# Channel mix of a hybrid encoder: token sums on VectorE instead of GpSimd, and another order of weights, sums and block additions

### What is the reference?

```python
h = x @ w_in                       # its last 3*1024 columns are gate_pre
...
gates = split(sigmoid(gate_pre), 3)
merged = gates[0] * (branches[0] @ w_branch[0])
for i in range(1, 3):
    merged = merged + gates[i] * (branches[i] @ w_branch[i])
x = layer_norm(alpha * x + merged @ w_o)
x = layer_norm(alpha * x + relu(x @ w_up)**2 @ w_down)
```

### What does the change do?

- `gate_x` 2 and 3, and the residuals of the four token sums, are made by VectorE; GpSimd makes `gate_x` 0 and 1 only. The counters (`sum_out`, `xo_out`) are moved accordingly.
- ScalarE casts job 3's weights before the four token sums' casts, and VectorE makes their residual before the four residuals of the token sums.
- In unit 0 the block additions C11, P1+P6, P1+P6+P7 and P5 stand in front of the sums of unit 1's weights, and ScalarE casts three of unit 1's factors after the first sigmoid of unit 0. Units 1 to 5 keep their order.

```diff
@@ -57,6 +57,7 @@
 GATE_UNITS = tuple((2 + 2 * _p, _b) for _p in range(3) for _b in range(2))
 NUNIT = len(GATE_UNITS)
 SUM_ORDER = (0, 2, 1, 3)
+TOKEN_STEPS = 2 + 4 + 4
 
 
 def pair_index(c, p):
@@ -73,7 +74,7 @@
 
 
 def sum_count(c, p, name):
-    return 4 + 4 * pair_index(c, p) + SUMS.index(name) + 1
+    return TOKEN_STEPS + 4 * pair_index(c, p) + SUMS.index(name) + 1
 
 
 def block_count(c, p, name):
@@ -1263,7 +1264,7 @@
                     pe.wait_ge(sem("sg_out"), JOBS - 1)
                 summed = {4: 3, 5: 0, 6: 1, 7: 2}.get(n)
                 if u == 0 and summed is not None:
-                    pe.wait_ge(sem("xo_out"), 13 + SUM_ORDER.index(summed) + 1)
+                    pe.wait_ge(sem("sum_out"), 6 + SUM_ORDER.index(summed) + 1)
                 tokens = gate_sum[summed] if summed is not None else tuple(quarter(x, {1: 0, 2: 2, 3: 3}[n]) for x in xp)
                 b = ps[at % 4][:, 0:HALF]
                 for k in range(4):
@@ -1789,6 +1790,9 @@
                     first_gated(PIECE_STEP[2::3].index(n))
             low_part(0, 0, 4 * P)
             low_part(1, 1, RAWN)
+            dve.wait_ge(sem("piece_mm"), PIECES + 1)
+            for i in (3, 2):
+                dve.tensor_tensor(gate_x[i], quarter(xp[0], i), quarter(xp[1], i), ALU.add).then_inc(sem("sum_out"), 1)
             dve.wait_ge(sem("oh_out"), 3)
             dve.tensor_tensor(op[2][1], oX, op[2][0], ALU.subtract).then_inc(sem("op_out"), 1)
 
@@ -1881,20 +1885,27 @@
             def gate_unit(u):
 
                 following = u + 1 < NUNIT
-                if following:
+                if u and following:
                     gate_sums(u + 1)
                 gate_add(u, "C11")
                 gate_add(u, "P1+P6")
-                if following:
+                if u and following:
                     gate_low(u + 1, "A11")
                     gate_low(u + 1, "A12")
                 gate_add(u, "P1+P6+P7")
-                if following:
+                if u and following:
                     gate_low(u + 1, "S23")
                 gate_add(u, "P5")
-                if following:
+                if u and following:
                     gate_low(u + 1, "S1")
+                if not u:
+                    gate_sums(u + 1)
+                    gate_low(u + 1, "A11")
+                    gate_low(u + 1, "A12")
                 gate_add(u, "C12")
+                if not u:
+                    gate_low(u + 1, "S23")
+                    gate_low(u + 1, "S1")
                 if following:
                     gate_low(u + 1, "S4")
                 gate_add(u, "C21")
@@ -1910,15 +1921,20 @@
 
             gated_job(0)
             low_part(2, 0, RAWN)
-            dve.wait_ge(sem("xo_out"), 13)
+            dve.wait_ge(sem("xo_out"), 11)
+            dve.wait_ge(sem("sum_out"), 2)
             x, t = gate_x, gate_sum_raw
             for n, (out, m, k) in enumerate(((t[0], x[1], x[0]), (t[2], x[3], x[1]), (t[1], x[3], t[0]),
                                              (t[3], x[2], t[1]))):
                 if n >= 2:
-                    dve.wait_ge(sem("sum_out"), 2 * n - 3)
+                    dve.wait_ge(sem("sum_out"), 2 * n - 1)
                 dve.tensor_tensor(out, m, k, ALU.subtract).then_inc(sem("sum_out"), 1)
             gated_job(1)
             low_part(3, 1, RAWN)
+            for n, i in enumerate(SUM_ORDER):
+                dve.wait_ge(sem("xo_high"), KT + n + 1)
+                dve.tensor_tensor(gate_sum[i][1], gate_sum_raw[i], gate_sum[i][0], ALU.subtract
+                                  ).then_inc(sem("sum_out"), 1)
             gated_job(2)
             gate_sums(0)
             for name in ("A11", "A12", "S23"):
@@ -2496,7 +2512,7 @@
 
             def gate_sum_high(n):
 
-                act.wait_ge(sem("sum_out"), 4)
+                act.wait_ge(sem("sum_out"), 6)
                 act.copy(gate_sum[SUM_ORDER[n]][0], gate_sum_raw[SUM_ORDER[n]]).then_inc(sem("xo_high"), 1)
 
             def gate_high(u, name):
@@ -2554,22 +2570,25 @@
                         branch_high(u, j)
                 gate_keep(u)
                 if following:
-                    for name in ("A11", "A12", "S23", "S1", "S4"):
+                    for name in ("A11", "A12", "S23", "S1", "S4") if u else ("A11", "A12"):
                         gate_high(u + 1, name)
                 else:
                     act.wait_ge(sem("product_mm"), product_count(0, u, 7))
                     high_part(QO, 0, QO // 2 + 1)
                 gate_of_unit(u, 0)
+                if not u:
+                    for name in ("S23", "S1", "S4"):
+                        gate_high(u + 1, name)
                 if following:
                     gate_high(u + 1, "A22")
                 gate_of_unit(u, 1)
 
             gate_of_job(0)
             high_part(2, 0, 2, RAWN)
+            gate_of_job(1)
+            high_part(3, 1, 2, RAWN)
             for n in range(4):
                 gate_sum_high(n)
-            gate_of_job(1)
-            high_part(3, 1, 2, RAWN)
             gate_high(0, "A11")
             gate_of_job(2)
             gate_high(0, "A12")
@@ -2793,13 +2812,9 @@
                 piece_low(n)
             pool.wait_ge(sem("oh_out"), 2)
             pool.tensor_tensor(op[1][1], oS, op[1][0], ALU.subtract).then_inc(sem("xo_out"), 1)
-            for n, i in enumerate((0, 1, 3, 2)):
-                pool.wait_ge(sem("piece_mm"), PIECES + n // 2)
+            pool.wait_ge(sem("piece_mm"), PIECES)
+            for i in range(2):
                 pool.tensor_tensor(gate_x[i], quarter(xp[0], i), quarter(xp[1], i), ALU.add).then_inc(sem("xo_out"), 1)
-            for n, i in enumerate(SUM_ORDER):
-                pool.wait_ge(sem("xo_high"), KT + n + 1)
-                pool.tensor_tensor(gate_sum[i][1], gate_sum_raw[i], gate_sum[i][0], ALU.subtract
-                                   ).then_inc(sem("xo_out"), 1)
             for u in range(NUNIT):
                 for j in range(2):
                     pool.wait_ge(sem("piece_high"), PIECES + 2 * u + j + 1)
```

### Where does the old version spend its time?

The page is one execution under the profiler, slowest core; times in us unless marked ns, Lnnn a source line. Parts: engine busy times, 40 slices in busy tenths (PEclk is TensorE's granted clock), DMA queues, the critical chain, the costliest instruction groups (busy, mean ns, idle before and its releaser), DMA issues.

```text
span 1167.6 us, 17874 instructions
## 1 busy us (share of the span) xinstructions
PE 1131.7 (97%) x7145; PEld 1009.4 (86%) x7145; DVE 677.1 (58%) x1042; ACT 470.4 (40%) x887; POOL 191.2 (16%) x121
## 2 busy tenths in 40 slices
PE   9999998998989999998899999999999999999997
PEld 8999986686558888898899988998899899889975
DVE  3766347332376555566778646446696368348657
ACT  4453365214464454633333332232365137315620
POOL 3233313111441121265011001100000000000000
PEclk9999999999998999999899999999999999999999
DMA  6223242006262332240222261123222322322142
GB/s 228 73 74 117 73 103 24 17 10 212 72 229 79 109 112 78 75 145 11 99 91 73 91 202 51 37 72 112 69 73 66 115 73 72 105 76 73 55 127 90
DMA packets 55252, 106.90 MB, mean 92 GB/s; under 512 B 11102, under 2 KB 32134, under 8 KB 54022
## 3 DMA queue, kind: packets, MB, share of 16 engines
q1 hardware_dynamic: 55174, 105.81, 28.3%
HBM read 99.32 MB, written 7.40 MB: 91 GB/s over the span
## 4 chain that ended last, share of the span: by engine, by line
PE 79%; DVE 3%; issue 1%; ACT 1%; DMA 1%; SPq 0%; DVEq 0%; ACTq 0%
PE psum L1304 23%; PE psum L809 15%; PE psum L1423 13%; PE psum L1271 6%; PE psum L1288 4%; PE psum L947 3%; PE psum L926 3%; PE psum L905 2%; PE psum L1153 1%; PE psum L1170 1%; PE psum L929 1%; PE psum L1132 1%; PE psum L1116 1%; PE psum L953 1%; PE psum L1177 1%
## 5 line engine op out<-in xcount | busy, mean ns | idle before, releaser
L1304 PE MATMUL psum<-w_high,hid_low 128*128 128x512 f32 x280 | 108.9, 389 | 0.0
L1304 PE MATMUL psum<-w_high,hid_high 128*128 128x512 f32 x280 | 108.9, 389 | 0.0
L1304 PE MATMUL psum<-w_low,hid_high 128*128 128x512 f32 x280 | 108.9, 389 | 0.0
L1723 DVE TENSOR_TENSOR w_low<-raw,w_high 128x1024 fp32r<-128x1024 f32 (+2 forms) x44 | 59.4, 1350 | 80.1 <-ACT w_high L2399 79.7
L2399 ACT CAST w_high<-raw 128x1024 fp32r<-128x1024 f32 (+2 forms) x44 | 47.0, 1069 | 128.3 <-PE psum L1304 104.9
L809 PE MATMUL psum<-xa_high,wa_high 128*128 128x320 f32 x320 | 74.1, 313 | 1.7 <-DVE xa_low L1499 1.7
L809 PE MATMUL psum<-xa_high,wa_low 128*128 128x320 f32 x320 | 72.9, 309 | 0.0
L809 PE MATMUL psum<-xa_low,wa_high 128*128 128x320 f32 x320 | 72.8, 309 | 0.0
L1304 PEld LDWEIGHTS psum<-w_high,hid_low 128*128 128x128 f32 x280 | 52.6, 188 | 10.9
L1304 PEld LDWEIGHTS psum<-w_high,hid_high 128*128 128x128 f32 x280 | 52.6, 188 | 10.8
L1304 PEld LDWEIGHTS psum<-w_low,hid_high 128*128 128x128 f32 x280 | 52.6, 188 | 10.7
(11 more groups left out here) (443 smaller groups left out, 3071.9 us busy)
## 6 DMA issues: line engine op xcount, KB each, us to landing
raw<-w_tiles SPq DMA_DIRECT2D x60, 512.0 KB, 3.6
ring<-w_h SPq DMA_DIRECT2D x18, 512.0 KB, 3.7
ring<-w_piece SPq DMA_DIRECT2D x24, 256.0 KB, 2.7
gate_raw<-w_mix SPq DMA_DIRECT2D x12, 512.0 KB, 4.5
pair_raw<-w_tiles SPq DMA_DIRECT2D x12, 512.0 KB, 4.5
work<-cmkT SPq DMA_DIRECT2D x8, 512.0 KB, 4.2
work<-cmv SPq DMA_DIRECT2D x8, 512.0 KB, 5.1
raw<-w_mix SPq DMA_DIRECT2D x13, 256.0 KB, 2.9
```

The lines of the kernel that those rows point to most:

```text
L1304: mm = pe.matmul(column_quads(ps[bank][:, :]), act[part][:, k, tok(t)], column_quads(weights[weight])[:, :, kk * P:(kk + 1) * P], start=st ...
L1723: dve.tensor_tensor(w_low[slot][:, 0:width], raw[slot][:, 0:width], w_high[slot][:, 0:width], ALU.subtract).then_inc(sem("low_out"), 1)
```

### How fast was the old version?

| | us |
|---|---|
| median of three runs | 1168.97 |
| lowest and highest | 1168.65, 1169.33 |
| the profiled execution | 1169.33 |
| its span in the profile | 1167.6 |
| TensorE matmul (PE) busy | 1131.7 (97%) |
| VectorE (DVE) busy | 677.1 (58%) |
| ScalarE (ACT) busy | 470.4 (40%) |
| GpSimd (POOL) busy | 191.2 (16%) |

### What happened to the run time?

Run time went down by 1.1%.

| | before | after |
|---|---|---|
| median, us | 1168.81 (4 runs) | 1154.68 (4 runs) |
| lowest and highest, us | 1167.37, 1169.33 | 1154.41, 1158.44 |
| span of the profiled run, us | 1167.6 | 1152.6 |

The ratio is 0.9889, with a 95% interval from 0.9866 to 0.9911: the changed kernel is faster by 0.9% to 1.3%. The forecast was 1156.1 us, with a range from 1153.8 to 1160.5.

The account below looks back on a forecast made before the run. TensorE was taken to bound the kernel; two waits and their low clock, 5.0 + 3.8 + 1.7 + 2.9 = 13.4 us, go, giving 1155.6 us. Half a microsecond for a small wait made it 1156.1 us, range 1153.8 to 1160.5.

Parts of the forecast that it names:

- Two waits, 5.0 and 3.8 us: TensorE stands still before the fourth mix job and inside the first gate unit; the change ends both waits.
- first wait: Before the fourth mix job, 5.0 us: ScalarE casts its weights late, and VectorE's residual takes 4.43 us beside GpSimd's sums.
- Lower clock after each wait: TensorE's granted clock, 0.86 over 11.8 us and 0.79 over 13.8 us, costs 1.7 and 2.9 us; goes with the waits.
- second wait: Inside the first gate unit, 3.8 us: block additions stand behind VectorE's 5.04 us wait for the next unit's weights.
- Half a microsecond for a small wait: At the load for unit 2, which follows VectorE's later last residual: allowance raising 1155.6 to 1156.1 us.
- The rival: At unit 0's end, TensorE waits for unit 1's delayed residuals longer than both waits together: about 1173 us; slower 0.03.

### Why was the prediction right?

The changed kernel takes 1154.68 us against 1168.81, ratio 0.9889, because TensorE, which bounds the kernel, no longer stands still at two places, each of which also cost time at TensorE's lower clock. In the stretch from the first mix job to the third gate unit it needs 80.97 us instead of 94.31, and these 13.34 us are nearly the whole difference. The forecast added up the two waits and their low clock to 13.4 us, so its sum was right to 0.1 us in this stretch.

- *Two waits, 5.0 and 3.8 us, both on TensorE's path, both ended.* Right. With the block additions alone, only the wait in front of the fourth job was left (5.1 us, stretch 87.71 us); with all but the block additions, only the wait inside the first unit (3.5 us, stretch 87.25 us). Their costs above the changed kernel's stretch, 6.74 and 6.28 us, add up to 13.02 us: ended in this way they are independent. They are not so for every cure: with only ScalarE's cast order changed, the first wait went but the second grew from 3.8 to 5.7 us, since GpSimd's residuals then held up VectorE's work for the first unit.
- *Lower clock after each wait, 1.7 and 2.9 us.* Right: those two kernels lost 1.6 and 2.8 us at a lower granted clock (0.69 over 5 us, 0.60 over 7 us) behind their one wait, and the changed kernel has 1.00 throughout. Not every wait costs this: with only one block addition in front of the next unit's sums, TensorE waited 1.7 us and the clock stayed at 1.00.
- *The first wait comes from a late cast on ScalarE and from GpSimd beside VectorE.* Right as a pair, but the prediction did not split them. Moving just the four residuals of the token sums to VectorE cut the wait from 5.0 to 1.6 us: 3.4 us were VectorE's operations held up by GpSimd's (4.43 us instead of 1.75 for the weights' residual, 1.55 instead of 0.83 for the addition ahead of it), 1.6 us the late cast. And the cures overlap. Changing only ScalarE's order ended this wait with the sums still on GpSimd; moving the sums ended it with ScalarE's order old (stretch 81.24 us). What must not happen is to put the token sums in front of the fourth job's weights on both engines: with all sums on VectorE and GpSimd idle, the wait was 5.4 us again. In the changed kernel the residual of the fourth job's weights, forecast to be done some 4 us before TensorE gets there, was done 5.8 us before (at 522.93, TensorE at 528.77).
- *The second wait: the block additions stood behind sums that waited for a load.* Right. VectorE's order alone ended it: with ScalarE's order in the first unit left as it was, the stretch is 80.97 us just the same. The load itself still lands late (ScalarE waits 6.7 us for it); it only holds TensorE up no more. Whether an earlier load alone would have ended the wait was not tried.
- *Half a microsecond for a small wait at the load of the next unit.* This term wasn't there: no wait of TensorE in the stretch. VectorE does wait 0.54 us for that load, and its additions are still in time. The margin is thin: with only the four residuals of the token sums moved to VectorE and ScalarE's cast order old, VectorE ran later and TensorE waited 0.3 us there.
- *The rival, that VectorE's additional work delays the second unit's weights.* It did not happen: VectorE's busy time stayed at 676 us, as what it took over (six operations of about 1.45 us) came back from operations no longer held up by GpSimd (2.7 us of it from the residual of the fourth job's weights alone).

What of the change is not needed: the new order in ScalarE's first unit, and either ScalarE's cast order or part of the move to VectorE. With both orders new and all sums on GpSimd the stretch was 82.31 us, 1.34 longer than the changed kernel's, the one part that the move adds by itself; with only the residuals, or only the additions that make `gate_x`, on GpSimd it was 80.97 us. No variant was faster than the changed kernel beyond the uncertainty: TensorE has no wait left in this stretch. The measured difference of the medians, 14.1 us, is 0.8 us above the stretch's; the start of the stretch moved by up to 5.8 us between profiles of kernels that are the same ahead of it, so this is within that scatter, whose cause stays open. With this scatter it is partly luck that the median came within 1.4 us of the forecast; the 13.4 us of the sum are not, as each of the two waits was measured by itself.

### What carries over to other kernels?

Where TensorE waits, look at what stands ahead of the awaited operation in the releasing engine's own order: the second wait here, and part of the first, were operations ready to run behind others that were not, or that nobody needed yet. Price a wait of several us with the slow clock behind it, which here added 1.5 to 2.9 us to waits of 3.5 to 5.7 us, and nothing to single waits of 1.6 and 1.7 us. And read the same operation's duration at two places: the VectorE operation that took 0.68 us in one place and 3.45 in another was standing behind GpSimd, and moving GpSimd's work over to VectorE then left VectorE's busy time as it was.

### What did the runs show of the hardware?

- A VectorE operation whose two inputs lie in SBUF stood still beside GpSimd's subtractions until one of these had ended: the 128x512 sum took 0.68 us alone and 3.45 us beside them, and ended 0.55 us behind the end of GpSimd's last one (539.81 against 539.26; in another kernel 536.67 against 536.11). Operations with one input in PSUM did not: the 128x320 product with a gate took 0.88 us a pair with GpSimd at work and 0.89 us without. It goes the other way too: in the kernel before, GpSimd's last subtraction started at 533.70, while VectorE's residual was under way, and took 4.43 us, where the first took 2.97. The Trainium skill, "SBUF — State Buffer", section "Who interferes with whom", says that a VectorE instruction with two SBUF inputs contends with a GpSimd instruction that reads SBUF, that the port pair they share is an exclusive lock, and that issue order decides who blocks. The traces agree: in these rows the one that started later ended later.
- TensorE's clock: in the kernel before it was still at 1.00 for most of the 5.0 us wait, fell to 0.50 (1.2 GHz) about when TensorE started again, and stayed there for about 3.3 us of work; in the 3.8 us wait it fell about 1.1 us before TensorE started again, and stayed at 0.50 for about 5.7 us of work. So the shorter wait cost more clock (2.9 against 1.7 us). Why the lengths differ was not tried.
